# Order of products in the expert units, of the branch projections, and of some vector work around them, in a two-layer decoder kernel

## The chip, the cores and the metric

The kernel runs on one core of a Trainium2 chip. The metric is the device time of one execution in microseconds, as the median of the runs. One further execution was recorded by the hardware profiler; every row below is from it.

The names of the engines: PE (TensorE, matrix products; PEld is its loading of weights), DVE (VectorE), ACT (ScalarE), POOL (GpSimd) and SP (SyncE, which here only issues the transfers).

## The reference

Two layers, each a token mixer and a channel mixer, over 256 tokens of width 1024:

```
h = rms_norm(x, mix_pre_g) * (1 + sc_m) + sh_m            # scale, shift, gate from c @ ada_w
z = h @ w_in                                              # 8208 columns
A: GLU -> causal depthwise conv (31 taps) -> LayerNorm -> silu
B: stick-breaking attention, 8 heads
C: gated linear attention, 4 heads, chunks of 64, learned decay; RMS norm; * silu(gg)
y = (sigmoid(g_a) * (A @ w_conv_out) + sigmoid(g_b) * (B @ w_sb_out)
     + sigmoid(g_c) * (C @ w_gla_out)) @ w_o
x = x + g_m * rms_norm(y, mix_post_g)
h = rms_norm(x, ffn_pre_g) * (1 + sc_f) + sh_f
y = SwiGLU with 2816 columns (layer 0), or the top 2 of 8 SwiGLU experts with 3584 columns (layer 1)
x = x + g_f * rms_norm(y, ffn_post_g)
```

## The kernel before

**Units.** All large weights stream from memory in units of 1 MB ([128, 2048] floats), six buffers deep (`raw`). Each unit is split into two rounded parts: ACT copies it to a high part (line 593, in the experts line 842), DVE subtracts to get the low part (line 1002, in the experts line 1315). The activations are split in the same way. A product of a unit is then three products for each pair of tiles: high weights by high activations, high by low, and low by high. The semaphore `hi_written` counts high parts and `raw_taken` low parts; `consumed` counts the units that PE has finished.

**Order.** Every engine runs a program of its own, written out in the order of the list of units that `plan()` makes, and waits on semaphores. For the mixer, the code of an engine at step `i` of a layer takes the unit one or two steps ahead, then does the side work that `hook(layer, i)` lists for that step. An engine works strictly in its order, so an instruction that waits holds all behind it.

**Mixer.** Steps 0 to 29 of a layer are the 30 units of `w_in`. Between them stand the attention, the linear attention and the convolution: `gla_cum`, `gla_decay` (lines 1211 to 1214, which need three exponentials of ACT, lines 762 to 764) and `gla_states` (line 1227) on DVE; `gla_turn` (line 1852, needs `gla_decay`) and `gla_out` (line 1878, needs `gla_states`) on PE; DVE runs up to six convolution taps a step (line 1177). Steps 30 to 35 are the six halves of the three branch projections (line 1745); a half is called (branch, half), with branch 0 the convolution, 1 the attention and 2 the linear attention. DVE multiplies each half by its gate out of PSUM (line 1253), POOL adds branches 0 and 1 (line 568), DVE adds branch 2 (line 1257), ACT makes the high part of the sum (line 663), DVE the low part (line 1304). Steps 36 to 39 are `w_o`; the first of them goes by `project_merged` (line 1652), which waits for its own low weights, and then for each quarter of the merged sum.

**Dense channel mixer.** The first two units are multiplied before the norm is known and scaled afterwards (`scale_unit`, line 1134), which also frees the PSUM bank that unit 3 writes. The first down unit (line 1760) waits for `ff_split`, the split product of the two.

**Experts.** Eight steps of 42 units; in a step seven tiles of two gate and two up units (`gate_up`, line 2033), and two down units each (`down`, line 2050). `gate_up` waits for the low part before its first product (`moe_begin`) and then runs high, high, low for each of four slices. At the end of a step the activations of the last tile are turned on PE (line 2062), copied by ACT (line 952), subtracted by DVE (line 1473), and then used by the last two down units. In the steps but the last, the gathering of the next expert's tokens (line 2072) stands in between. After the last step come `scatter` (lines 2094 and 2095) and the final norm. `keep_warm` (line 1592) is used elsewhere: products of constants into a bank that nobody reads.

## Time and profile before

| | |
|---|---|
| median of 3 runs | 1782.52 us (1782.36 to 1784.28) |
| the profiled execution | 1784.1 us, of which the span is 1782.4 us |
| PE busy | 1757.6 us, 99% |
| PEld, DVE, ACT, POOL busy | 87%, 85%, 64%, 10% |
| transfers | 524.91 MB, mean 295 GB/s |

The span runs from the first to the last instruction; the 1.7 us around it are in the time and in no row. The ends of matrix products are modelled, so a busy PE may still have short gaps; the starts of the products show them.

### The profile page before, as it was taken

The numbers are of one execution on the slowest core, as the hardware profiler recorded it, in microseconds if no ns is written. First come the engines' busy times: TensorE is split into PE (matmuls) and PEld (weight loads), VectorE is DVE, ScalarE is ACT, GpSimd is POOL, SyncE is SP. The second block draws the span as 40 slices with busy tenths as digits, with TensorE's granted clock in tenths as the row PEclk, the third lists the DMA queues.
The fourth block names the chain that finished last, engine by engine and source line by source line (L and its number), as shares of the span: only waits on it lengthen the run. The fifth ranks groups of instructions, "written<-read, shape, count | busy, mean of one in ns | idle before, by whom it ended". The sixth has DMA issues, their size and how long they took to land.

```text
span 1782.4 us, 28675 instructions
## 1 busy us (share of the span) xinstructions
PE 1757.6 (99%) x10853; PEld 1557.2 (87%) x10854; DVE 1522.5 (85%) x1444; ACT 1136.3 (64%) x968; POOL 185.8 (10%) x158
## 2 busy tenths in 40 slices
PE   9999999999999999999999999999999999999997
PEld 7999999999999999968888888888888888888885
DVE  7899888999777784769898898898888988988986
ACT  5556476333464556567777777777777776777774
POOL 0395010000029400100000000000000000000000
PEclk9999999999999999999999999999999999999999
DMA  9854655999734343539989989899899899898992
GB/s 386 316 186 160 225 179 217 356 380 375 301 142 166 136 149 142 194 137 361 374 341 372 367 336 382 337 363 371 331 372 376 324 377 369 332 378 341 360 372 96
DMA packets 72820, 524.91 MB, mean 295 GB/s; under 512 B 8145, under 2 KB 8273, under 8 KB 9122
## 3 DMA queue, kind: packets, MB, share of 16 engines
q1 hardware_dynamic: 72578, 523.51, 76.8%
q8 instruction: 61, 1.00, 0.2%
q0 software_dynamic: 160, 0.23, 0.0%
q14 instruction: 21, 0.17, 0.0%
HBM read 522.65 MB, written 1.05 MB: 294 GB/s over the span
## 4 chain that ended last, share of the span: by engine, by line
PE 90%; DVE 5%; ACT 2%; issue 1%; DMA 1%; SPq 0%; DVEq 0%; ACTq 0%
PE bank L2033 34%; PE bank L1635 19%; PE bank L2050 17%; PE bank L1760 3%; PE bank L1717 3%; PE bank L1732 3%; PE bank L2072 2%; PE bank L2062 1%; PE bank L1582 1%; PE bank L1693 1%; DVE w_lo L1002 1%; DVE arena L1177 1%; DVE arena L1253 1%; ACT w_hi L593 1%; DMA raw<-in_stream 1%
## 5 line engine op out<-in xcount | busy, mean ns | idle before, releaser
L1315 DVE TENSOR_TENSOR w_lo<-raw,w_hi 128x2048 fp32r<-128x2048 f32 x224 | 509.8, 2291 | 80.2 <-ACT w_hi L842 79.6
L842 ACT ACTIVATE w_hi<-raw 128x2048 fp32r<-128x2048 f32 x224 | 429.4, 1917 | 99.6 <-PE bank L2050 70.5
L2033 PE MATMUL bank<-acts 128*128 128x512 f32 x1248 | 304.3, 393 | 0.0
L2033 PE MATMUL bank<-w_hi,acts 128*128 128x512 f32 x960 | 297.4, 391 | 0.0
L1315 DVE TENSOR_TENSOR acts<-raw,acts 128x2048 fp32r<-128x2048 f32 x112 | 256.2, 2288 | 21.1 <-ACT acts L842 20.5
L2033 PEld LDWEIGHTS bank<-acts 128*128 128x128 f32 x1248 | 231.3, 188 | 46.7 <-DVE acts L1315 0.4
L842 ACT ACTIVATE acts<-raw 128x2048 fp32r<-128x2048 f32 x112 | 215.0, 1920 | 72.3 <-PE bank L2033 69.9
L2050 PE MATMUL bank<-w_hi,acts 128*128 128x512 f32 x832 | 256.6, 390 | 0.0
L1002 DVE TENSOR_TENSOR w_lo<-raw,w_hi 128x2048 fp32r<-128x2048 f32 x82 | 190.9, 2328 | 41.1 <-ACT w_hi L593 40.8
L593 ACT ACTIVATE w_hi<-raw 128x2048 fp32r<-128x2048 f32 x82 | 156.6, 1912 | 95.1 <-PE bank L1635 66.8
L2033 PEld LDWEIGHTS bank<-w_hi,acts 128*128 128x128 f32 x960 | 179.0, 188 | 36.2
L1635 PE MATMUL bank<-acts,w_hi 128*128 128x256 f32 x1632 | 200.8, 281 | 1.1 <-DVE arena L1134 1.1
L1635 PEld LDWEIGHTS bank<-acts,w_hi 128*128 128x128 f32 x1632 | 193.8, 189 | 3.2 <-issue 2.7
L2033 PE MATMUL bank<-w_lo,acts 128*128 128x512 f32 x480 | 186.9, 389 | 0.0
L2050 PEld LDWEIGHTS bank<-w_hi,acts 128*128 128x128 f32 x832 | 156.6, 188 | 32.5
L2050 PE MATMUL bank<-w_lo,acts 128*128 128x512 f32 x416 | 162.1, 390 | 0.0
L1016 DVE SCALAR_TENSOR_TENSOR raw<-raw,arena 128x1024 f32<-128x1024 f32 x96 | 115.6, 1241 | 15.4 <-DMA raw<-in_stream 10.6
L2033 PEld LDWEIGHTS bank<-w_lo,acts 128*128 128x128 f32 x480 | 90.1, 188 | 18.9
L1635 PE MATMUL bank<-acts,w_lo 128*128 128x256 f32 x816 | 103.1, 279 | 0.0
L1177 DVE SCALAR_TENSOR_TENSOR arena<-arena 128x256 f32<-128x256 f32 x180 | 99.3, 611 | 0.8 <-DVE arena L1227 0.3
L1635 PEld LDWEIGHTS bank<-acts,w_lo 128*128 128x128 f32 x816 | 98.4, 189 | 0.0
L540 POOL TENSOR_SCALAR arena<-arena 128x256 f32<-128x256 f32 x60 | 93.0, 1549 | 0.0
(281 smaller groups left out, 2188.4 us busy)
## 6 DMA issues: line engine op xcount, KB each, us to landing
raw<-in_experts SPq DMA_DIRECT2D x336, 1024.0 KB, 4.9
raw<-in_stream SPq DMA_DIRECT2D x161, 1024.0 KB, 6.4
arena<-in_x_t SPq DMA_DIRECT2D x2, 512.0 KB, 4.6
out_t<-arena SPq DMA_DIRECT2D x4, 256.0 KB, 2.5
arena<-in_vecs SPq DMA_DIRECT2D x1, 224.0 KB, 5.3
arena<-in_glr_w POOLq DMA_DIRECT2D x2, 64.0 KB, 4.7
arena<-in_a POOLq DMA_DIRECT2D x2, 32.0 KB, 5.2
arena<-in_router POOLq DMA_DIRECT2D x1, 32.0 KB, 2.9
```

Of the source, the lines that this page charges most:

```text
L540: pool.tensor_scalar(product, src, w, None, ALU.mult).then_inc(pool_products, 1)
L593: act.activation(w_hi[SLOT[u]], raw[:, slot, :], ACT.Copy).then_inc(hi_written, 1)
L842: act.activation(expert_hi[s], raw[:, slot, :], ACT.Copy).then_inc(hi_written, 1)
L1002: dve.tensor_tensor(w_lo[SLOT[u]], raw[:, POS[u] % RAW, :], f32(w_hi[SLOT[u]]), ALU.subtract).then_inc(raw_taken, 1)
L1016: ins = dve.scalar_tensor_tensor(w, w, 1.0, cond[row], ALU.mult, ALU.mult, accum_out=ar[:, at:at + 1])
L1177: ins = dve.scalar_tensor_tensor(acc, src, w, acc, ALU.mult, ALU.add)
L1315: dve.tensor_tensor(expert_lo[s], raw[:, slot, :], f32(expert_hi[s]), ALU.subtract).then_inc(raw_taken, 1)
L1635: mm = pe.matmul(out[:, c, :], w[:, 256 * k + P * c:256 * k + P * c + P], h[:, k, :], start=(first and k == 0 and n == 0 and c == 0), stop ...
L1717: mm = pe.matmul(two(bank[c // 2])[:, c % 2, :], w[:, P * c:P * c + P], h[:, k, :], start=(k == 0 and n == 0 and c % 2 == 0), stop=(k == K ...
L1732: mm = pe.matmul(out[:, t, :], h[:, k, P * t:P * t + P], w[:, 256 * k:256 * k + 256], start=(first and t == 0 and k == 0 and n == 0), stop ...
L2033: mm = pe.matmul(bank[b][:, :], (xe_hi if high else xe_lo)[:, c:c + P], w[:, 512 * kk:512 * kk + 512], start=(half == 0 and kk == 0 and n ...
L2050: mm = pe.matmul(bank[5 + d][:, :], (ae_hi if high else ae_lo)[odd][:, c:c + P], w[:, 1024 * f + 512 * d:1024 * f + 512 * d + 512], start= ...
```

## The change

There are seven edits.

1. `plan()`: the halves come in the order (1,0), (1,1), (0,0), (2,0), (0,1), (2,1).
2. ACT computes the gates of branch 2 at step 33, not 34.
3. DVE runs `gla_decay` of step 22 before that step's taps, not after.
4. DVE finishes and splits branch 2 at step 31, not 32.
5. DVE runs the first `scale_unit` of the dense mixer before it takes unit 3, not after.
6. `gate_up` does the eight products with the high weights behind the wait for the high part, then waits for the low part and does the four products with it.
7. In the last expert step PE runs `warm_and_down`: two products of constants into bank 7, then down unit 40 in the order high weights by high activations, low by high, high by low, each behind its own wait.

```diff
-        for b, h in ((1, 0), (1, 1), (0, 0), (0, 1), (2, 0), (2, 1)):
+        for b, h in ((1, 0), (1, 1), (0, 0), (2, 0), (0, 1), (2, 1)):
...
-                if i in (31, 32, 34):
-                    b = {31: 1, 32: 0, 34: 2}[i]
+                if i in (31, 32, 33):
+                    b = {31: 1, 32: 0, 33: 2}[i]
...
                 if i == 25:
                     gla_states(layer)
+                if i == 22:
+                    gla_decay(layer)
                 if (4 if layer else FIRST + 1) <= i < 26:
                     taps(layer, i)
...
-                if i == 22:
-                    gla_decay(layer)
...
-                if i == 32:
+                if i == 31:
                     dve.wait_ge(gg_silu, layer + 1)
                     link(dve.tensor_tensor(gla_o, gla_o, gg, ALU.mult))
                     split(br_hi[2], br_lo[2], gla_o, c_split, layer + 1)
...
+                        if i == 3:
+                            scale_unit(FFN_UNITS[0], silu_g[0])
                         take(u)
...
                         if i == 3:
-                            scale_unit(FFN_UNITS[0], silu_g[0])
                             scale_unit(FFN_UNITS[1], prod[0])
...
+            def moe_begin_high(step, k, rounds=0):
+                _, _, s, w = moe_unit(step, k, rounds)
+                pe.wait_ge(hi_written, w + 1)
+                return s
+
             def gate_up(step, k, b, half, rounds=0):
 
-                s = moe_begin(step, k, rounds)
+                s = moe_begin_high(step, k, rounds)
                 for kk in range(4):
                     c = P * (4 * half + kk)
-                    for n, (w, high) in enumerate(parts(s, expert_hi, expert_lo)):
-                        mm = pe.matmul(bank[b][:, :], (xe_hi if high else xe_lo)[:, c:c + P],
-                                       w[:, 512 * kk:512 * kk + 512],
-                                       start=(half == 0 and kk == 0 and n == 0),
-                                       stop=(half == 1 and kk == 3 and n == 2))
+                    for n, xe in enumerate((xe_hi, xe_lo)):
+                        pe.matmul(bank[b][:, :], xe[:, c:c + P], expert_hi[s][:, 512 * kk:512 * kk + 512],
+                                  start=(half == 0 and kk == 0 and n == 0), stop=False)
+                moe_begin(step, k, rounds)
+                for kk in range(4):
+                    c = P * (4 * half + kk)
+                    mm = pe.matmul(bank[b][:, :], xe_hi[:, c:c + P], expert_lo[s][:, 512 * kk:512 * kk + 512],
+                                   start=False, stop=(half == 1 and kk == 3))
                 mm.then_inc(consumed, 1)
...
+            def warm_and_down(step):
+
+                s = moe_begin(step, EU - 2)
+                for _ in range(2):
+                    pe.matmul(bank[7][:, :], ones, area(C_ID, 4 * P), start=True, stop=True)
+                pe.wait_ge(ae_hi_done, step * FT + FT)
+                for n, (w, ae) in enumerate(((expert_hi[s], ae_hi), (expert_lo[s], ae_hi), (expert_hi[s], ae_lo))):
+                    if n == 2:
+                        pe.wait_ge(ae_split, step * FT + FT)
+                    for f in range(2):
+                        for d in range(2):
+                            mm = pe.matmul(bank[5 + d][:, :], ae[0][:, P * f:P * f + P],
+                                           w[:, 1024 * f + 512 * d:1024 * f + 512 * d + 512],
+                                           start=False, stop=False, skip_group_check=True)
+                mm.then_inc(consumed, 1)
...
-                pe.wait_ge(ae_split, step * FT + FT)
-                for half in range(2):
-                    down(step, EU - 2 + half, 0, half, FT - 1, last=True)
+                if ahead:
+                    pe.wait_ge(ae_split, step * FT + FT)
+                    down(step, EU - 2, 0, 0, FT - 1, last=True)
+                else:
+                    warm_and_down(step)
+                down(step, EU - 1, 0, 1, FT - 1, last=True)
```

DVE in layer 0, from the split of branch 2 on, before. `w_lo` and `raw` rows are the low part of a unit; a bank of PSUM belongs to half a branch half: 3 and 4 to (0,0), 5 and 6 to (0,1), 0 and 1 to (2,0).

```order
L1002 TENSOR_TENSOR w_lo<-raw,w_hi 128x2048 [waits hi_written,gla_split]
L1253 TENSOR_TENSOR arena<-bank3,arena 128x512 [waits gates_ready,unit_consumed]
L1253 TENSOR_TENSOR arena<-bank4,arena 128x512
L1002 TENSOR_TENSOR w_lo<-raw,w_hi 128x2048 [waits hi_written]
L1253 TENSOR_TENSOR arena<-bank5,arena 128x512 [waits unit_consumed]
L1253 TENSOR_TENSOR arena<-bank6,arena 128x512
L1253 TENSOR_TENSOR arena<-bank0,arena 128x512 [waits gates_ready,unit_consumed]
L1257 TENSOR_TENSOR arena<-arena 128x512 [waits branch_added,bank_read_0]
L1253 TENSOR_TENSOR arena<-bank1,arena 128x512
L1257 TENSOR_TENSOR arena<-arena 128x512 [waits branch_added,bank_read_1]
L1002 TENSOR_TENSOR w_lo<-raw,w_hi 128x2048 [waits hi_written]
```

DVE at the same place in the changed kernel. Here banks 1 and 2 in the first rows belong to (1,1), 5 and 6 to (2,0), and 0 and 1 at the end to (0,1).

```order
L1002 TENSOR_TENSOR w_lo<-raw,w_hi 128x2048 [waits hi_written,gla_split]
L1253 TENSOR_TENSOR arena<-bank1,arena 128x512 [waits unit_consumed]
L1253 TENSOR_TENSOR arena<-bank2,arena 128x512
L1002 TENSOR_TENSOR w_lo<-raw,w_hi 128x2048 [waits hi_written]
L1253 TENSOR_TENSOR arena<-bank3,arena 128x512 [waits gates_ready,unit_consumed]
L1253 TENSOR_TENSOR arena<-bank4,arena 128x512
L1002 TENSOR_TENSOR w_lo<-raw,w_hi 128x2048 [waits hi_written]
L1253 TENSOR_TENSOR arena<-bank5,arena 128x512 [waits gates_ready,unit_consumed]
L1257 TENSOR_TENSOR arena<-arena 128x512 [waits branch_added,bank_read_5]
L1253 TENSOR_TENSOR arena<-bank6,arena 128x512
L1257 TENSOR_TENSOR arena<-arena 128x512 [waits branch_added,bank_read_6]
L1253 TENSOR_TENSOR arena<-bank0,arena 128x512 [waits unit_consumed]
```

The split of branch 2 moved ahead of one low part and one pair of gate products, and the two additions of half (2,0) now stand before the gate products of (0,1). The number of DVE instructions is the same. Another low part, that of the first unit of `w_o`, follows both.

DVE in layer 0 at step 22 in the changed kernel. The taps are the row of line 1177; before, the taps of this step stood between the first row and the copy of line 1211.

```order
L1002 TENSOR_TENSOR acts<-raw,acts 128x2048 [waits hi_written]
L1211 COPY arena<-arena 128x16 [waits exponentials_ready]
L1212 TENSOR_TENSOR arena<-arena 128x1024 [waits dve_step]
L1213 TENSOR_TENSOR arena<-arena 128x1024 [waits dve_step]
L1214 TENSOR_TENSOR arena<-arena 128x1024 [waits dve_step]
L1177 SCALAR_TENSOR_TENSOR arena<-arena 128x256 [waits conv_taps] x6
```

Only the place of the six taps changed: the wait for the exponentials now comes directly behind the low part of unit 23.

## Rows read from the trace of the kernel before

**Rows 1.** Waits of PE, whole span: line, releaser, us in total, times, longest.
```profile
PE bank L1852 <- DVE arena L1214: 0.7, 1, 0.7
```
**Rows 2.** Chain that ended last, in the last expert: start us, us, what.
```profile
1723.35 10.91 PE bank L2033 x48
```
**Rows 3.** Timeline, a branch half in layer 1: start us, us, engine, line, operands, count.
```profile
719.36 3.79 PE L1745 MATMUL bank<-acts,w_hi 128*128 128x256 f32 x32
...
722.99 1.98 PE L1745 MATMUL bank<-acts,w_lo 128*128 128x256 f32 x16
...
724.80 3.79 PE L1745 MATMUL bank<-acts,w_hi 128*128 128x256 f32 x32
```
**Rows 4.** Timeline, first expert; in brackets the idle time before and its releaser.
```profile
792.70 2.60 PEld L2033 LDWEIGHTS bank<-acts 128*128 128x128 f32 x12 [0.37 <-DVE acts L1315]
...
795.56 0.42 PEld L2062 LDWEIGHTS bank<-arena 128*128 128x128 f32 x4 [0.27 <-DVE arena L1468]
```
**Rows 5.** Timeline, end of the last expert.
```profile
1756.96 0.60 ACT L952 ACTIVATE acts<-bank 128x512 fp32r<-128x512 f32 x1 [1.18 <-PE bank L2062]
1758.02 0.68 DVE L1473 TENSOR_TENSOR acts<-bank,acts 128x512 fp32r<-128x512 f32 x1
...
1758.81 4.19 PE L2050 MATMUL bank<-acts 128*128 128x512 f32 x12 [1.88 <-DVE acts L1473]
...
1765.77 0.40 PE L2050 MATMUL bank<-w_lo,acts 128*128 128x512 f32 x1
```
**Rows 6.** Timeline, `keep_warm` before the router, four products of constants.
```profile
767.74 1.88 PE L1592 MATMUL bank<-arena 128*128 128x512 f32 x4
```
**Rows 7.** Stretches: busy us of PE, PEld, DVE, ACT, POOL, granted clock (1.00 full), DMA.
```profile
757.00:771.00 14.00, 11.71 (x41) 6.36 (x41) 10.33 (x23) 8.76 (x15) 1.81 (x1) 1.00 0.26 95
1758.70:1760.20 1.50, 1.40 (x6) 1.21 (x7) 0.00 (x1) 0.00 (x0) 0.00 (x0) 1.00 0.04 11
1760.50:1763.50 3.00, 3.00 (x8) 2.33 (x8) 0.00 (x0) 0.00 (x0) 0.00 (x0) 0.50 0.02 5
```
**Rows 8.** Timeline, decay and states of layer 0.
```profile
167.93 1.04 ACT L764 ACTIVATE arena<-arena 128x1024 f32<-128x1024 f32 x1
...
168.10 2.46 DVE L1177 SCALAR_TENSOR_TENSOR arena<-arena 128x256 f32<-128x256 f32 x6
...
187.25 3.03 DVE L1227 SCALAR_TENSOR_TENSOR arena<-arena,bank 128x128 f32<-128x128 f32 x8
...
190.40 0.71 PE L1878 MATMUL bank<-arena 128*128 128x128 f32 x4
```
**Rows 9.** Timeline, end of the branches in layer 1.
```profile
710.21 1.29 DVE L1253 TENSOR_TENSOR arena<-bank,arena 128x512 f32<-128x512 f32 x2 [1.40 <-ACT arena L806]
...
715.37 1.21 DVE L1299 TENSOR_TENSOR arena<-arena 128x1024 f32<-128x1024 f32 x1
...
717.35 1.23 DVE L1062 TENSOR_TENSOR acts<-arena,acts 128x1024 fp32r<-128x1024 f32 x1
...
722.02 3.08 DVE L1002 TENSOR_TENSOR w_lo<-raw,w_hi 128x2048 fp32r<-128x2048 f32 x1
722.90 3.35 POOL L568 TENSOR_TENSOR arena<-arena 128x512 f32<-128x512 f32 x1
...
729.69 2.28 DVE L1002 TENSOR_TENSOR w_lo<-raw,w_hi 128x2048 fp32r<-128x2048 f32 x1
...
732.02 0.74 PE L1652 MATMUL bank<-acts,w_hi 128*128 128x256 f32 x4 [1.62 <-DVE w_lo L1002]
```
**Rows 10.** Timeline, start of the dense mixer.
```profile
307.03 2.28 DVE L1002 TENSOR_TENSOR w_lo<-raw,w_hi 128x2048 fp32r<-128x2048 f32 x1
...
310.06 3.88 PE L1635 MATMUL bank<-acts,w_hi 128*128 128x256 f32 x32 [1.10 <-DVE arena L1134]
...
314.38 0.69 DVE L1062 TENSOR_TENSOR acts<-arena,acts 128x512 fp32r<-128x512 f32 x1
...
315.59 5.92 PE L1760 MATMUL bank<-acts 128*128 128x256 f32 x48
```

## The prediction, made before the changed kernel was run

> **What bounds the kernel now.** I read the waits of PE first, then the chain of waits, then the timeline at each place that the seven edits touch, and last the granted clock in short stretches. PE is the bound: nearly the whole chain is matrix products, and in the experts they start 10.91/48 = 0.227 us apart [rows 2] with no gap at the borders of units. So an edit can gain only where PE stands still. The waits show few such places: one of 0.7 us before `gla_turn` in layer 0 [rows 1], one of 1.62 us before the first unit of `w_o` in layer 1 (layer 0 has the same, with the same rows) [rows 9], one of 1.10 us in the dense mixer [rows 10], and one of 1.88 us at the end of the last expert [rows 5]. For each I ask what is late next.
>
> **Products with the high weights first.** This adds a wait in the middle of each of 8 x 28 = 224 units and takes the low part off the start. In all of the experts PE waited for a low part once, 0.37 us in the first step [rows 4]. That gain is taken back at once: the next thing PE does after that unit is the turning of a tile, which already waited 0.27 us for DVE's product [rows 4], and DVE comes to that product by its own queue, not by PE. If PE arrives 0.37 us earlier it waits longer there. Value 0, bounds -0.4 and 0. What does the extra wait cost? The branch units already have one in the middle: their 32 high products run from 719.36 to 722.99, 0.113 us each, the low ones follow without a gap, and the next unit starts at 724.80, 16 x 0.113 us later [rows 3]. So 0 when the low part is there; the experts differ in that the wait is on a computed value inside a loop. The waits at the start of each unit there are of that kind too, and cost nothing in rows 2. Value 0; the upper bound is taken in the rivals.
>
> **End of the last expert.** Before: the turning is done when ACT's copy starts at 1756.96; the copy ends at 1757.56, DVE's subtraction at 1758.70, and PE starts again at 1758.81 after 1.88 us idle [rows 5]. Its last product starts at 1765.77; the next could start about 1766.0. That is 7.19 us for 24 products, where 24 x 0.227 = 5.45 us would do. The difference of 1.74 us is the clock: 1.00 just after the restart, 0.50 between 1760.5 and 1763.5 [rows 7], that is 1.2 instead of 2.4 GHz, after PE had stood still. After: two products of constants take 2 x 0.43 = 0.86 us (four take 1.88, of which the last one's own 0.59 is only its length: (1.88 - 0.59)/3 = 0.43) [rows 6]. From about 1756.8 they reach 1757.7, when the high part, ready at 1757.56, is there. The four high and four low-weight products run to 1757.7 + 8 x 0.227 = 1759.5, so the wait for DVE's part (1758.70) is hidden. PE starts 1.1 us earlier and, with no idle time, keeps the clock, as it did at 1.00 in a stretch with `keep_warm` and several short pauses [rows 7]. Sum: -1.1 - 1.7 = -2.8 us. Bounds: -1.1 if the clock falls all the same, -2.9. Everything behind it (scatter, norm, stores) hangs on the last product and shifts with it.
>
> **Decay before the taps.** It looks like a gain of 0.7 us [rows 1]. After: DVE comes to the decay at 168.10 instead of after the six taps, but the third exponential of ACT ends only at 168.97 [rows 8]. DVE stands still for 0.87 us, then does decay and taps. The decay is ready about 1.5 us earlier than before, and `gla_turn` has no wait: -0.7. But DVE is now 0.87 us late with all that follows, and in layer 0 it has no idle time up to the end of the states, 187.25 + 3.03 = 190.28, for which `gla_out` waits; it starts at 190.40 [rows 8]. PE would be there at about 189.6 and waits until about 191.25. So the wait moves, and the net is +0.85 us. In layer 1 PE does not wait for the decay and starts `gla_out` some 2 us after the states, so 0. Bounds for this edit: -0.7 and +0.9.
>
> **Branch halves.** Times are of layer 1; layer 0 is alike. Here DVE is the engine behind. Branch 2's split (3.2 us, from 715.37 to 717.35 + 1.23) now stands right behind the first gate products (from 710.21, 1.2 us) and ends at 714.65 [rows 9]; PE is ready for half (2,0) at 713.92, one unit of 5.44 before 719.36, and waits 0.7 us. It then ends (2,0) at 720.1, (0,1) at 725.5 and (2,1) at 731.0, against 730.24 before (724.80 + 5.44) [rows 3]. The low part of the first `w_o` unit is what PE waited for, until 732.02 [rows 9]. When is it ready now? DVE does the same work minus nothing, gains 0.5 us of former idle time, but has to wait 0.8 us for the high part of unit 35, since that needs (2,0) to be done. What decides is POOL. A POOL addition takes about 1.27 us alone and was stretched to 3.35 while DVE made a low part; that low part, issued at 722.02, took 3.08 instead of 2.28 [rows 9]. The 1.27 is an estimate: the addition runs on for about 1.25 us behind the end of that low part at 725.1. Gate products out of PSUM are not stretched. I read this as the two taking turns: each waits out the other's instruction. Placing the instructions by hand under this rule gives: low part 35 from 722.4 to 724.6, additions of (2,0) with a blocked 0.6 us until 727.9, gate products of (0,1) until 729.1, POOL's third addition from 728.7 to 730.0, hence the low part of `w_o` from 730.0 to 732.2, where it ended at 731.97. PE starts `w_o` 0.2 us later than before. The last two quarters hang on DVE too: it comes to them 0.2 us later, and POOL's fourth addition, which was over before, now stands in the way of line 1257 for 0.55 us. Together +0.75 us a layer, +1.5 for both. Bounds per layer: -1.6 (the whole wait goes) and +1.6 (the fourth addition gets in ahead of the low parts and blocks them for a further addition of 1.27 us, of which some 0.8 is seen).
>
> The Trainium skill, page "SBUF — State Buffer", section "SBUF: two separate sides", says that a DVE instruction with two SBUF inputs and a GpSimd instruction that reads SBUF lock one shared port pair for a whole instruction, and the other is fully blocked. By that rule the sum is the one just made; if instead both were only slowed in proportion (2.28 to 3.08), the two low parts would be slowed by 0.8 each, the fourth addition would block nothing, and the branches would cost +0.3 a layer. The trace agrees with the page: 3.35 is 1.27 plus nearly one low part.
>
> **Dense mixer.** The first `scale_unit` needs only the unit done at 303; behind it DVE's queue is the same work: low part 2.28, second scaling, low part, product, split. PE no longer waits at 310.06 and starts 1.10 us earlier. But the first down unit, at 315.59, needs the split product, which ends at 314.38 + 0.69 = 315.07 [rows 10] before and after, as DVE has been busy from 307.03 on. So PE starts the down unit at 315.12: -0.47 us. Bounds -1.1 and 0.
>
> **Sum.** +0.85 + 1.5 - 0.47 - 2.8 + 0 = -0.9 us (rounded). Against the profile's own 1784.1 that is 1783.2. The profiled execution is 1.6 us above the median of the three runs, 1782.52, so for the median I say 1782.5 - 0.9 = 1781.6 us. 0.2%, about what a measurement of this kernel can tell from no change, is 3.6 us; the forecast is within.
>
> **Rivals.**
> - *The three mixer edits do what they look like.* DVE is less tied than I place it: decay -0.7, branches -1.6 twice, dense -1.1, end -2.8: -9.0, 1773.5 us; with half of the branch wait -7.4. For it: 1.62 us of plain waiting in each layer, and half (2,0)'s additions are now done before (2,1) ends. Against: DVE is without idle time in that stretch, and no DVE instruction was removed. 0.16.
> - *The clock falls all the same at the end.* Only -1.1 there: 1783.3. For it: PE does little but turning and constants for a microsecond. Against: 1.00 in the `keep_warm` stretch. 0.1; the time stays within 0.2%.
> - *The middle wait in the expert loops is exposed.* Slower than before. Each of 224 units would show a short step of PE's sequencer. It decides from (3.6 + 0.9)/224 = 0.02 us a unit on, where the result passes +3.6. At 0.04, a sixth of a product, it is +9.0 - 0.9 = +8.1, 1790.6 us. For it: a wait on a computed value in the middle of a unit is in no row. Against: no gap at the starts of units, which have the same. 0.07.
>
> **How the numbers follow.** The forecast has 0.67. With the clock rival that is 0.77, are within 0.2% but for their edges, of which I give 0.03 to faster and 0.02 to slower. Faster by over 0.2%: 0.16 + 0.03 = 0.19. Slower: 0.07 + 0.02 = 0.09. Same: 0.72. The range reaches to the upper bounds of branches (+1.6 more) and the lower clock price above, 1785.0, and below to half of the first rival, 1776.5.
>
> **What would show it.** The profile after should have: the last expert's down unit starting within 0.1 us of the high part and the clock at 1.00 to the end; no wait at line 1852 in layer 0 but one of over 1 us before `gla_out`; a wait of about 0.7 us before half (2,0), and the first unit of `w_o` still delayed, with more POOL additions stretched; a wait of about 0.5 us at the first down unit; and expert products 0.227 us apart. The prediction is wrong if the products of the experts lie further apart, if `gla_out` starts without a wait, or if the first `w_o` unit starts at once.

## The result: slower by 3.6 us, and where the profile after puts it

Twenty runs of each kernel: 1786.12 us after (1785.66 to 1787.67) against 1782.57 us before, ratio 1.0017, 95% interval 1.0012 to 1.0023. The forecast was 1781.6 us and no change, with a range from 1776.5 to 1785.0; the time lies above that range. The change itself is 0.17%.

The runs of the kernel before are not one heap. They lie near 1782.4 and near 1784.2. The share of the upper group differs between the comparisons: 7 of 20 here, 8 of 33 beside e1 to e4, over half beside e5 to e8, where the two groups also run into each other. The one profile shown ahead of the prediction (1784.1) is of the upper group; a second one, of 1782.4, is in experiment e5. The runs of the changed kernel are one heap around 1786.1, with one run at 1787.7. So the difference that the edits make is read against the lower group, +3.7 us.

The waits of PE after: engine, line, releaser, us in total, times, longest. The lines named here keep their numbers up to 1304; behind it they are one or more higher than before.

```profile
PE bank L1653 <- DVE w_lo L1002: 2.8, 2, 1.4
...
PE bank L1879 <- DVEq L1231: 1.3, 1, 1.3
PE bank L1746 <- DVE acts L1062: 1.2, 2, 0.6
PE bank L1653 <- DVE acts L1304: 1.0, 2, 0.5
PE bank L1653 <- ACT acts L663: 0.9, 2, 0.5
PE bank L2119 <- DVE acts L1489: 0.6, 1, 0.6
PE bank L1761 <- DVE acts L1062: 0.5, 1, 0.5
```

The wait of [rows 1] is gone and one of 1.3 us stands before `gla_out`; the wait for the low part of `w_o` [rows 9] fell only from 1.62 to 1.4 us, and three more stand around it in each layer: 0.6 us before half (2,0), 0.5 us inside the first quarter of `w_o`, for the low part of that quarter (line 1304), and 0.5 us before the third quarter, for its high part (line 663), where 0.2 us stood before. The wait of 1.88 us at the end [rows 5] is gone; 0.6 us stand before the scatter, as 0.7 us do in the profile of e5.

The timeline of the branches in layer 1, after (start us, us, engine, line, operands, count, in brackets the idle time before and its releaser), where [rows 9] show before:

```profile
723.81 2.56 POOL L568 TENSOR_TENSOR arena<-arena 128x512 f32<-128x512 f32 x2 [65.98 <-DVE arena L1253]
725.15 3.36 DVE L1002 TENSOR_TENSOR w_lo<-raw,w_hi 128x2048 fp32r<-128x2048 f32 x1 [0.90 <-ACT w_hi L593]
...
731.91 4.59 POOL L568 TENSOR_TENSOR arena<-arena 128x512 f32<-128x512 f32 x2 [5.54 <-DVE arena L1253]
732.28 3.07 DVE L1002 TENSOR_TENSOR w_lo<-raw,w_hi 128x2048 fp32r<-128x2048 f32 x1
...
735.27 2.37 DVE L1304 TENSOR_TENSOR acts<-arena,acts 128x512 fp32r<-128x512 f32 x2
```

The fourth addition and the two instructions of line 1304, one by one:

```profile
733.16 3.34 POOL L568 TENSOR_TENSOR arena<-arena 128x512 f32<-128x512 f32 x1
735.27 1.77 DVE L1304 TENSOR_TENSOR acts<-arena,acts 128x512 fp32r<-128x512 f32 x1
736.97 0.68 DVE L1304 TENSOR_TENSOR acts<-arena,acts 128x512 fp32r<-128x512 f32 x1
```

DVE loses time in three places. It stands 0.90 us for ACT's high part of unit 35; in that pause POOL does its first addition and begins the second, so the low part that follows takes 3.36 us in place of 2.28. The low part of `w_o` meets the third addition: 3.07. And the fourth addition, which waited behind that low part, goes ahead of the first instruction of line 1304, which takes 1.77 us in place of 0.68; the second is not held. The two take 2.37 us where they take 1.28 otherwise, and PE waits for the first.

The decay and the states of layer 0, against [rows 8]; then the end of the last expert, against [rows 5]; then its clock, against [rows 7] (busy us of PE, PEld, DVE, ACT, POOL, granted clock, DMA share, GB/s):

```profile
169.29 0.18 DVE L1211 COPY arena<-arena 128x16 f32<-128x16 f32 x1 [0.82 <-ACT arena L764]
...
188.45 3.03 DVE L1227 SCALAR_TENSOR_TENSOR arena<-arena,bank 128x128 f32<-128x128 f32 x8
191.59 0.60 PE L1879 MATMUL bank<-arena 128*128 128x128 f32 x3 [1.26 <-DVEq L1231]
```
```profile
1761.28 1.88 PE L2072 MATMUL bank<-arena 128*128 128x512 f32 x4
1761.48 0.60 ACT L952 ACTIVATE acts<-bank 128x512 fp32r<-128x512 f32 x1 [1.18 <-PE bank L2087]
...
1762.60 3.33 PE L2079 MATMUL bank<-acts 128*128 128x512 f32 x12
...
1769.25 0.38 PE L2119 MATMUL bank<-selection_turned,acts 128*128 128x256 f32 x1 [0.60 <-DVE acts L1489]
```
```profile
1762.60:1765.60 3.00, 3.00 (x14) 2.28 (x13) 0.62 (x2) 0.00 (x0) 0.00 (x0) 1.00 0.02 5
```

DVE's stand of 0.82 us before the decay comes back as 1.26 us of PE before `gla_out`, as predicted. At the end, the two products of constants are four records, 1.88 us, not two: the high part is there at 1762.08, and the first record of the down unit starts at 1762.60, the second only at 1763.24, behind the last record of the constants.

### The profile page after: what moved, and what is told of

Read it like the earlier page. It is cut to its first block, busy times and chain, and to the rows that moved or that the text cites. A ratio compares the mean times of both kernels' runs of the same rounds, so it can differ in the third digit from the quotient of the medians.

```text
span 1785.0 us, 28882 instructions
## 1 busy us (share of the span) xinstructions
PE 1760.1 (99%) x10857; PEld 1557.8 (87%) x10858; DVE 1524.6 (85%) x1444; ACT 1136.1 (64%) x968; POOL 186.3 (10%) x158
## 3 DMA queue, kind: packets, MB, share of 16 engines
HBM read 522.65 MB, written 1.05 MB: 293 GB/s over the span
## 4 chain that ended last, share of the span: by engine, by line
PE 89%; DVE 7%; ACT 2%; issue 1%; DMA 0%; ACTq 0%; DVEq 0%
PE bank L2039 22%; PE bank L1636 17%; PE bank L2059 17%; PE bank L2044 11%; PE bank L1761 3%; PE bank L1718 3%; PE bank L1733 3%; PE bank L1583 2%; PE bank L2097 2%; DVE arena L1177 1%; PE bank L2087 1%; PE bank L1694 1%; DVE w_lo L1002 1%; PE bank L1746 1%; DVE arena L1253 1%
## 5 line engine op out<-in xcount | busy, mean ns | idle before, releaser
L2059 PE MATMUL bank<-w_hi,acts 128*128 128x512 f32 x832 | 256.1, 389 | 0.0
L2039 PE MATMUL bank<-w_hi,acts 128*128 128x512 f32 x960 | 239.0, 391 | 0.0
L2039 PE MATMUL bank<-acts 128*128 128x512 f32 x832 | 209.8, 394 | 0.0
L2039 PEld LDWEIGHTS bank<-acts 128*128 128x128 f32 x832 | 153.2, 188 | 30.1
L2059 PE MATMUL bank<-w_lo,acts 128*128 128x512 f32 x416 | 161.9, 389 | 0.0
L2044 PE MATMUL bank<-w_lo,acts 128*128 128x512 f32 x480 | 128.3, 389 | 0.0
L2044 PE MATMUL bank<-acts 128*128 128x512 f32 x416 | 111.2, 389 | 0.0
L540 POOL TENSOR_SCALAR arena<-arena 128x256 f32<-128x256 f32 x60 | 102.5, 1708 | 0.0
```

The lines of the kernel that those rows point to most:

```text
L540: pool.tensor_scalar(product, src, w, None, ALU.mult).then_inc(pool_products, 1)
L2039: pe.matmul(bank[b][:, :], xe[:, c:c + P], expert_hi[s][:, 512 * kk:512 * kk + 512], start=(half == 0 and kk == 0 and n == 0), stop=False)
L2044: mm = pe.matmul(bank[b][:, :], xe_hi[:, c:c + P], expert_lo[s][:, 512 * kk:512 * kk + 512], start=False, stop=(half == 1 and kk == 3))
L2059: mm = pe.matmul(bank[5 + d][:, :], (ae_hi if high else ae_lo)[odd][:, c:c + P], w[:, 1024 * f + 512 * d:1024 * f + 512 * d + 512], start= ...
```

## The experiments

Edits are on the kernel before unless said otherwise. "Lower group" is the lower of the two heaps of a kernel's runs.

**e1, the branch edits alone** (layer order, gates, split).

```
-        for b, h in ((1, 0), (1, 1), (0, 0), (0, 1), (2, 0), (2, 1)):
+        for b, h in ((1, 0), (1, 1), (0, 0), (2, 0), (0, 1), (2, 1)):
...
-                    b = {31: 1, 32: 0, 34: 2}[i]
+                    b = {31: 1, 32: 0, 33: 2}[i]
...
-                if i == 32:
+                if i == 31:     # split of branch 2
```

> The kernel before with the branch edits alone (order of the halves, gates of branch 2 at step 33, split of branch 2 at step 31). Theory (A), turns on the port: both layers lose what the trace after shows for them, +1.75 us each, so +3.5 us (about 1786.0). In the profile DVE's low part of unit 35 waits for ACT's high part, then stands against a POOL addition and takes 3.3 to 3.4 us, the low part of the first w_o unit 3.0 to 3.1 us, and the line-1304 pair behind it over 2 us in place of 1.3. Rival (B), my recorded sum: +0.75 a layer, +1.5 us (about 1784.0); the rest of the trace after would then belong to the other edits or to scatter between executions. Rival (C): the halves only lose because the decay edit had moved DVE; alone 0 in layer 1.

Measured: 1787.63 us, ratio 1.0025 [1.0016, 1.0034]; two runs at 1785.8 and 1785.9, the other nine from 1787.1 to 1788.0. In its profile (1788.0) DVE shows the pattern of after: 3.34 us for low part 35, 3.07 for that of `w_o`, 2.37 for the pair. The clock:

```profile
259.00:262.40 3.40, 3.40 (x17) 3.40 (x18) 3.33 (x6) 0.93 (x2) 0.00 (x0) 0.50 0.64 270
736.50:740.50 4.00, 4.00 (x22) 4.00 (x23) 3.84 (x7) 1.57 (x3) 0.16 (x2) 0.57 0.57 240
780.50:783.50 3.00, 2.90 (x20) 2.77 (x21) 1.28 (x7) 1.19 (x2) 0.00 (x0) 0.62 0.00 0
783.50:786.00 2.50, 2.50 (x19) 2.50 (x19) 0.00 (x0) 0.60 (x1) 0.00 (x0) 0.77 0.00 0
```

It falls three times, in `w_o` of layer 0, in `w_o` of layer 1 and at the router, and not in the last expert. From the third instruction of line 1304 in layer 1 (739.45 against 735.44 in e5) to the first expert's products (786.83 against 781.07) this run loses 1.75 us more. The edits are read in the stretches before: from `gla_out` to the third instruction of line 1304 in layer 0 they cost 2.03 - 0.29 = 1.74 us against e5, from the first down unit to the same instruction in layer 1 4.01 - 2.24 = 1.77 us, together 3.5. (A fall begins near the end of each stretch, but the profile after, without one there, gives 1.74 and 1.82.) The two lower runs give 1785.8 - 1782.4 = 3.4 us. A holds, B and C fall. No run near 1785.8 was profiled, so that the upper heap is the clock alone is inferred.

**e2, the end alone, two products of constants.**

```
...
+                    warm_and_down(step)
+                down(step, EU - 1, 0, 1, FT - 1, last=True)
```

> The kernel before with warm_and_down alone in the last expert. Theory (A), two warm products are too long: they take about 1.35 us and PE starts 0.5 us behind the high part, and the scatter waits 0.6 us for the split result: -1.9 us (about 1780.6), clock 1.00 from the last expert to the scatter. Rival (B), my recorded sum: -2.8 us (1779.7), PE's first down product within 0.1 us of the end of ACT's copy.

Measured: 1782.12 us, ratio 0.9996 [0.9987, 1.0005], all runs from 1781.7 to 1782.7. Neither: the clock is 1.00 and PE is late as A says, but the gain is 0.3 to 0.5 us. The upper heap is gone and the lower one hardly moved.

**e3, the decay alone.**

```
+                if i == 22:
+                    gla_decay(layer)
                 if (4 if layer else FIRST + 1) <= i < 26:
                     taps(layer, i)
```

> The kernel before with the decay moved ahead of the taps, alone. Theory (A), the wait moves: +0.8 us (about 1783.4), no wait of PE before gla_turn in layer 0, one of about 1.3 us before gla_out, both only in layer 0. Rival (B), first impression of the page: -0.7 us (1781.9), the wait before gla_turn goes and nothing comes.

Measured: 1783.79 us, ratio 1.0006 [0.9997, 1.0015], with a lower group at 1783.2 to 1783.8. `gla_out` starts at 190.82 where e5 has 189.93, +0.89 us, after a wait of 1.21 us; nothing in layer 1. Kernels without an edit ahead of `gla_out` start it between 189.87 (e12) and 190.93 us (e7), so one pair of profiles would not settle 0.89; the lower groups, 1783.4 against 1782.4, say about 1.0. A holds.

**e4, end, scaling and high weights first, without branches and decay.**

```
+                    warm_and_down(step)
...
+                            scale_unit(FFN_UNITS[0], silu_g[0])     # ahead of take(u)
...
+                s = moe_begin_high(step, k, rounds)
```

> The kernel before with the end edit, the earlier scaling and high weights first, without the branch and decay edits. Theory (A), the losses are all in branches and decay: -1.9 (end) -0.3 (scaling) +0 (high first) = -2.2 us, 1780.4, faster than both kernels. Rival (B): high weights first costs something that the two traces hide, above 0.005 us in each of 224 units: then -1 us or less. Rival (C), my recorded sum for these three: -3.3 us, 1779.3.

Measured: 1781.60 us, ratio 0.9992 [0.9983, 1.0001], 0.5 us under e2. A holds in that all losses are in branches and decay; its 1780.4 is wrong by the clock term of e2, and so is C.

**e5, the kernel before once more** (no edit).

> The kernel before once more, unchanged. Its 33 runs fall into two groups, about 1782.4 and 1784.2 us; the one profile so far (1784.1) is of the upper group and has TensorE's clock at half for 3.4 us at the end of the last expert. Theory (A), the groups differ by that fall: a profile at about 1782.4 has 1.00 in the last expert's down units and the scatter starts 1.7 us earlier; the wait of 1.88 us is there all the same. Then the end edit can gain its clock term only against the upper group, and the median run never paid it. Rival (B): the groups differ elsewhere (start-up, DMA), and the fall is in every execution.

Measured: 1782.69 us, ratio 1.0000 [0.9990, 1.0009]; the profiled execution took 1782.40. Its end:

```profile
1756.74 0.60 ACT L952 ACTIVATE acts<-bank 128x512 fp32r<-128x512 f32 x1 [1.18 <-PE bank L2062]
...
1758.58 2.74 PE L2050 MATMUL bank<-acts 128*128 128x512 f32 x11 [1.88 <-DVE acts L1473]
...
1767.14 3.07 PE L1582 MATMUL bank<-arena 128*128 128x256 f32 x13
```
```profile
1758.50:1760.50 2.00, 1.92 (x9) 1.63 (x10) 0.00 (x0) 0.00 (x0) 0.00 (x0) 1.00 0.03 8
1760.50:1763.50 3.00, 3.00 (x15) 2.49 (x14) 0.00 (x0) 0.56 (x1) 0.00 (x0) 1.00 0.03 5
```

The same pause of 1.88 us, and the clock stays at 1.00 (2.4 GHz) where [rows 7] had 0.50. From ACT's copy to the first product of the norm it is 1767.14 - 1756.74 = 10.40 us; in the first profile 1768.84 - 1756.96 = 11.88. The difference, 1.48, and 0.22 us that this execution was ahead before, make the 1.7 us between the two profiles. The other profiles say the same. Of ten profiled kernels without the end edit all have the pause of 1.88 us; four show the fall in the last expert, and these take 11.80 to 11.88 us from the copy to the norm (the first profile, e3, e9, e15), the other six 10.22 to 10.40 (e1, e5, e8, e10, e12, e14). A holds: the usual run of the kernel before never paid what the edit was to save. The upper group is not always this fall: e14 and e13, profiled among the upper runs of their kernels, have a fall at the router instead, which costs 0.98 us there. The Trainium skill, page "TensorE: Matmul & The Clock Gate", section "Part 1: The HAM clock gate (the "warmup" mystery)", says that the moment at which the gate acts is not tied to the kernel's start and varies between runs of the same kernel; the profiles agree (with the same pause, the fall begins 0.4 to 1.5 us after PE's restart in four of them and does not come in six), and I had not weighed it.

**e6, the end with one product of constants, and e7, with none** (`range(1)` and `range(0)` in `warm_and_down`).

```
-                for _ in range(2):
+                for _ in range(1):
                     pe.matmul(bank[7][:, :], ones, area(C_ID, 4 * P), start=True, stop=True)
```

> The kernel before with warm_and_down, but one product of constants in place of two. Theory (A), the second product is what makes PE late: PE starts its down unit within 0.1 us of the end of ACT's copy, 0.4 to 0.5 us earlier than with two, and the median is 0.4 to 0.5 us under the 1782.1 of the kernel with two, with the clock at 1.00. Rival (B): PE's start hangs on something else (issue after the wait), no change. Rival (C): with less work in the pause the clock falls, +1.2 us against two.

> The kernel before with warm_and_down without any product of constants: PE stands still until ACT's copy is done (about 0.7 us), then does the high part. Theory (A), the products of constants are not needed for the clock, a pause of 0.7 us is short: as with one product, about 1781.6. Rival (B): the clock falls in part of the executions, and the runs split into two groups 1.7 us apart, as before.

Measured: 1781.27 us with one, 0.9991 [0.9982, 1.0000]; 1781.55 with none, 0.9990 [0.9981, 0.9999]. Both kernels' runs reach down to 1780.7. The rows of one:

```profile
1757.08 1.02 PE L2063 MATMUL bank<-arena 128*128 128x512 f32 x2
...
1757.93 3.01 PE L2070 MATMUL bank<-acts 128*128 128x512 f32 x12
```

ACT's copy runs from 1757.28 to 1757.88, and PE follows 0.05 us later. One product of constants is two records of 0.43 us. From the copy to the norm's first product it is 9.05 us with one, 9.13 with none, 9.97 with two, against 10.22 to 10.40 without the edit and without the fall. So A holds for both in the profiles, though between one and two the medians show 0.85 us and not the 0.5 expected: with two, the last record of the constants also holds the second down product, which starts 1.76 us after ACT's copy in e2 and 0.98 us after it in e6. The gain is in doing the high part before DVE's part is there; the constants add nothing that these profiles show, as the clock is 1.00 in both.

Whether the constants lower the number of falls is not settled. With two (e2, e4) none of 22 runs has a mean granted clock under 0.998; with one (e6, e11, e13) 9 of 33 have 0.997, with none (e7) 3 of 11, and these are the slowest runs of their kernels. So rival (B) of e7 is not excluded by the times. But the one such run that was profiled, that of e13, has its fall at the router, long before the constants:

```profile
774.80:778.00 3.20, 3.20 (x17) 3.20 (x16) 0.75 (x4) 1.19 (x2) 0.00 (x0) 0.50 0.00 0
```

**e8, high weights first alone.**

```
-                s = moe_begin(step, k, rounds)
+                s = moe_begin_high(step, k, rounds)
```

> The kernel before with high weights first in gate and up units, alone (224 units). Theory (A): 0, within 0.5 us of before at 1782.5, products 0.227 us apart in the experts. Rival (B): the wait in the middle of a unit costs 0.005 to 0.04 us each, +1 to +9 us.

Measured: 1782.48 us, ratio 0.9999 [0.9990, 1.0008], lower group 1782.0 to 1782.5 where before has 1781.7 to 1782.5 beside it. 224 waits in the middle of units cost nothing that can be measured. A holds.

**e9 and e10, POOL's additions cut to a thirty-second, in the kernel before and with the branch edits.**

```
-   pool.tensor_tensor(m, m, gates[:, 2 * q:2 * q + 2, :], ALU.add)
+   pool.tensor_tensor(merged[:, 2 * q:2 * q + 1, 0:16], merged[:, 2 * q:2 * q + 1, 0:16],
+                      gates[:, 2 * q:2 * q + 1, 0:16], ALU.add)
```

> The kernel before with POOL's four additions a layer cut from 128x512 to 128x16 values, so most of the sum of branches 0 and 1 is left out; the order of everything is as before. Theory (A), POOL's long additions hold DVE up: the low part of unit 35 takes 2.28 us in place of 3.08, and the wait before the first w_o unit falls from 1.62 to about 0.8 us in each layer, -1.6 us in all, about 1780.8 against 1782.4. Rival (B), no turns on a shared port, the 3.08 us has another cause: no change.

> The branch edits alone, with POOL's additions cut to 128x16 values in the same way (most of the sum of branches 0 and 1 is left out). Theory (A): the low parts fall from 3.36 and 3.07 to 2.28 us, the line-1304 pair from 2.37 to 1.3, PE's waits before w_o (1.4 + 0.5 + 0.5 us a layer) mostly go, and only the 0.6 us before half (2,0) stays: within 1.2 us of the kernel before with small additions, where with full ones the distance is 3.5 to 5 us. Rival (B), the loss lies in the order itself (DVE held by ACT's high part of unit 35 and the later (0,1)): the distance stays 3.5 us or more.

Measured: 1779.40 us, 0.9980 [0.9971, 0.9989], and 1780.32 us, 0.9985 [0.9976, 0.9994]. The distance between the two orders is 0.9 us, where with full additions it is 3.4: A for e10. By the profiles it is 0.38 us in layer 0 and 0.50 in layer 1, so about a quarter of the loss is in the order itself. Without POOL's load the old order gains 3.0 us, nearly twice what A said, since lines 1257 were held up too (1.14 and 1.07 us in e5, 0.69 each in e9). Two additions of e9 in layer 1, and the DVE instruction between:

```profile
720.16 0.22 POOL L568 TENSOR_TENSOR arena<-arena 128x16 f32<-128x16 f32 x1 [64.86 <-DVE arena L1253]
720.53 2.28 DVE L1002 TENSOR_TENSOR w_lo<-raw,w_hi 128x2048 fp32r<-128x2048 f32 x1
720.75 2.13 POOL L568 TENSOR_TENSOR arena<-arena 128x16 f32<-128x16 f32 x1 [0.37 <-DVE arena L1253]
```

The same small addition takes 0.22 us alone and 2.13 us when a low part runs: they end within 0.1 us of each other. That is a block for the whole instruction, not a slowing.

**e14 and e15, the branch edits with only the fourth, or only the first two, of POOL's additions cut.**

```
+   if q == 3:      # e15: q < 2
+       (the 128x16 addition of e9)
```

> The branch edits alone, with only the fourth of POOL's additions of a layer cut to 128x16 (most of that quarter's sum of branches 0 and 1 is left out). Theory (A): the line-1304 pair takes 1.3 us in place of 2.4, PE's waits of 0.5 us before the second and third quarter of w_o go, and each layer gains 1.1 us: 2.2 us off the 1785.8 of the lower group, about 1783.6. Rival (B): the low part of the first w_o unit (3.07 us) is what counts and the pair's delay is covered by PE's work: no more than 0.5 us off.

> The branch edits alone, with only the first two of POOL's additions of a layer cut to 128x16 (most of the sum of branches 0 and 1 in those quarters is left out). Theory (A): the low part of unit 35 takes 2.3 us in place of 3.35, and all behind it, the low part of w_o too, comes 1.1 us earlier in each layer: 2.2 us off, about 1783.6. Rival (B): half (0,1)'s products on PE end too late for DVE to come earlier, so the gain is lost in a wait of DVE: 0.

Measured: 1783.96 us, 1.0005 [0.9996, 1.0014], lower group at 1783.3 to 1784.1; and 1784.32 us, 1.0007 [0.9998, 1.0016], lower group at 1783.8 to 1784.3. Between the lower groups that is 1.9 us off e1's 1785.8 by either, where A said 2.2; e1's group is of two runs. The profiles, from `gla_out` and from the first down unit to the third instruction of line 1304 as above, give 1.16 and 1.09 us for e14 and 1.05 and 1.11 us for e15. A holds twice. e14, then e15 (lines behind 568 are three higher):

```profile
730.95 2.27 POOL L569 TENSOR_TENSOR arena<-arena 128x16 f32<-128x16 f32 x1
733.06 1.30 DVE L1307 TENSOR_TENSOR acts<-arena,acts 128x512 fp32r<-128x512 f32 x2
```
```profile
723.30 2.29 DVE L1005 TENSOR_TENSOR w_lo<-raw,w_hi 128x2048 fp32r<-128x2048 f32 x1 [0.90 <-ACT w_hi L596]
...
732.37 2.37 DVE L1307 TENSOR_TENSOR acts<-arena,acts 128x512 fp32r<-128x512 f32 x2
```

With a small fourth addition the pair takes 1.30 us again, PE's wait inside the first quarter of `w_o` is gone and that before the third is back at 0.2; with small first ones low part 35 takes 2.29, and the pair still 2.37. The two losses, about 1 us a layer each, are separate.

**e12, the early split of branch 2 alone.**

```
-                if i == 32:
+                if i == 31:
                     dve.wait_ge(gg_silu, layer + 1)
```

> The kernel before with the split of branch 2 at step 31 alone, the order of the halves and the gates as before. Theory (A): the low part before it is pushed back by 3.2 us but PE has other units' low parts ready, and the low part of w_o's first unit hangs on the same sum of DVE work: 0, wait before w_o as before (1.6 us). Rival (B): pushing the low part of (0,1)'s unit back makes PE wait there, +0.5 to +1 us a layer, which would then be part of what the branch edits cost.

Measured: 1781.71 us, ratio 0.9993 [0.9984, 1.0002], lower group 1781.2 to 1781.8, and a wait before `w_o` that fell:

```profile
PE bank L1652 <- DVE w_lo L1002: 2.2, 2, 1.1
```

Neither theory: it gains 0.54 us in layer 0 and 0.60 in layer 1. The order of the halves and the gates therefore cost more than e1 shows, about 3.5 + 1.1 = 4.6 us, if the two simply add; they were not run without the early split. In e5 DVE stood 0.46 us for the high part of a unit before that low part; now it does the split in this time. I had put that gain into the branch sum, but not seen that it stands alone.

**e11, one product of constants and the earlier scaling; e13, the early split besides.**

```
+                for _ in range(1):                      # in warm_and_down, e11 and e13
...
+            scale_unit(FFN_UNITS[0], silu_g[0])     # ahead of take(u), e11 and e13
...
+                if i == 31:                             # split of branch 2, e13
```

> The two edits that gained, the end with one product of constants and the earlier scaling in the dense mixer, nothing else. Theory (A): 1781.3 (end with one product) - 0.3 to 0.5 (scaling) = about 1780.9 us, the fastest so far, 1.5 us under before. Rival (B): the scaling gains nothing because the down unit waits for the product all the same: 1781.3.

> The end with one product of constants, the earlier scaling and the early split of branch 2 (order of the halves and gates as before). Theory (A), the gains add: 1781.0 - 1.0 = about 1780.0 us, 2.4 us under before. Rival (B): the early split takes DVE time away from a place where the other two need it: 1780.7 or more.

Measured: 1781.05 us, 0.9989 [0.9980, 0.9998], and 1779.93 us, 0.9981 [0.9972, 0.9990], all runs of e13 from 1779.3 to 1780.7. The gains add: e13 is 2.6 us under the kernel before in the medians of its comparison and 6.2 us under the changed kernel. In e11 the scaling is worth 0.48 us in the profile (first down unit at 314.86 against 315.97 in e6, which was 0.63 behind by `gla_out`), about 0.2 in the medians.

## Why the prediction was wrong, step by step

Two steps failed. The end edit was put at -2.8 us and gave -0.45: its clock term of 1.7 us was taken off a median that does not pay it, and the two products of constants were priced at half their length. The branches were put at +1.5 us and cost +3.56: the turns on the port were foreseen, but who comes first was wrong at two places.

The ledger, the profile after against that of e5, by the start times of the same instructions: `gla_out` +1.66, the third instruction of line 1304 in layer 0 +3.40, first down unit +2.93, first expert +4.75, ACT's last copy +4.74, first product of the norm +4.29, span +4.3. Of the first 1.66, the decay is 0.89 (e3); the other 0.77 no edit touches; kernels unedited up to there differ by as much (e3), and the profiled execution is 0.7 us above its kernel's median.

| Edit | Predicted | Measured |
|---|---|---|
| Decay before the taps | +0.85 | +0.89 |
| Branches, both layers | +1.5 | 3.40 - 1.66 + 4.75 - 2.93 = +3.56 |
| Dense scaling | -0.47 | 2.93 - 3.40 = -0.47 |
| High weights first | 0 | 4.74 - 4.75 = 0 |
| End | -2.8 | 4.29 - 4.74 = -0.45 |
| Sum | -0.9 | +3.5 |

*The end is the larger miss, 2.35 us, and it has two parts.* The clock term of 1.7 us was real in [rows 7], and e2, e4 and the changed kernel show that with two constants there is no upper heap. But the forecast subtracted it from a median whose runs don't pay it: the prediction noted that the profile lay 1.6 us above the median, took that for an offset of the execution and shifted the whole sum by it. The 1.6 was the term itself (between the two profiles 1.48 us are the fall and 0.22 us scatter). The three times shown (1782.36, 1782.52, 1784.28) had the two heaps in them already. The other part is "two products of constants take 2 x 0.43 = 0.86 us": [rows 6] are four records of two products, as the call before them is `keep_warm(("wo", layer, 2, 0), 2)`; the heading of these rows, "four products of constants", is wrong. At 0.86 us each two products take 1.72, so PE starts when the constants are done and not when the high part is there; of 1.1 us predicted for the wait 0.45 came. One product gives 1.35 (10.40 - 9.05). Both are 0.15 us less against the other five profiles without edit and fall (10.22 to 10.26), and the medians of e2 say 0.3.

*The branches, 2.0 us.* The mechanism was the one named, whole instructions by turns, and e9, e10, e14 and e15 show it. The size was off at two places where the order of arrival decides. The step "low part 35 from 722.4 to 724.6" had the start right (725.15, with all else 2.7 us late) but gave it 2.2 us alone. While DVE stands for ACT's high part, POOL does its first addition and begins its second at 725.1, just ahead: DVE is blocked 1.1 us (e15 gives it back). A pause of 0.8 us for that high part was in the prediction; what POOL does in it was not. The step that put POOL's fourth addition "in the way of line 1257 for 0.55 us" had it a turn late: it queues behind the low part of `w_o` and goes ahead of the first instruction of line 1304, 1.1 us (e14). My upper bound had one further addition ahead of the low parts, with +1.6; two such blocks came. I took +0.75 a layer between -1.6 and +1.6; measured are +1.74 and +1.82, just past it.

*Sums on record that do not come out.* The first rival's terms (-0.7, twice -1.6, -1.1, -2.8) add up to -7.8 us, not -9.0, and with half of the branch wait to -6.2, not -7.4; the range's lower end, 1776.5, is about what -6.2 gives. An addition in [rows 9] runs on for 1.15 us behind the low part (722.90 + 3.35 against 725.10), not 1.25; alone it takes 1.29 to 1.31 us in these traces. The forecast does not hang on these, and the result lies at the other end.

*Right:* the decay to 0.05 us, with its wait in the place named; the dense scaling to the hundredth in the profiles, with the wait of 0.5 us at the first down unit (that it is the hundredth is luck, the medians say 0.2 in e11 and 0.5 in e4); high weights first at zero; the wait of 0.6 us before half (2,0). The rival "the mixer edits do what they look like" falls, as does the exposed middle wait. The clock rival, -1.1 us at the end, would have been nearest the truth, for a reason it did not give.

*Open:* after its last down product PE comes to the scatter 0.5 to 1.1 us later (1.08 in e5, 1.01 with two constants, 0.72 with one, 0.52 with none), although DVE's part is ready 0.1 to 0.7 us before. No experiment took this apart. Nor is it shown why the kernel after, with the same branch edits, has one heap and no fall in its profile before the end of its products, where nine of eleven runs of e1 lie 1.3 to 2.3 us above the other two, with three falls in the one that was profiled.

## What to carry to other kernels

Before a term is subtracted from a median, look whether the median run pays it: where the times shown lie in two heaps, a profile is of one of them, and a clock fall found in it is worth the share of runs that have it. Count work by what the source issues, not by the records of a row: two calls can be four records. Where two engines take whole-instruction turns at SBUF, the order in which they arrive is the price; place the waits of each (here ACT's high part) before deciding who is first, and when two cases lie far apart ask which arrival decides instead of choosing between them.

## What the runs showed of the hardware

- A POOL addition of 128x16 takes 0.22 us alone and 2.13 us when it comes 0.2 us after the start of a DVE subtraction of 2.28 us (e9). The same subtraction against a full POOL addition takes 2.97 (e12) to 3.36 us (after). In the profile after, the one held back gets the next turn: POOL's fourth addition, held by the low part, goes ahead of the DVE instruction queued behind that low part, which takes 1.77 us in place of 0.68.
- After the same pause of 1.88 us TensorE's clock fell to 0.50 in four of ten profiled executions (of kernels without the end edit), 0.4 to 1.5 us after the restart, and stayed at 1.00 in six. The fall made the stretch from the copy to the norm 1.4 to 1.7 us longer. With the pause cut to 0.78 us (e7) the clock stayed at 1.00 in the one profile.
- In e1 the clock was also at 0.50 from 259.0, 1.8 us after PE's restart behind the wait of 1.4 us before `w_o`; at the router a fall cost 0.98 us (e13, e14).
- A 512-column product of plain f32 constants is recorded as two of 0.43 us at full clock, 0.86 us in all, where a product of the split weights of the same shape starts 0.227 us after the one before.
